# Summing the squared chunks of every RMS norm on GpSimd, with one matmul over the partitions

**Profiler page.** How to read it: one execution, slowest core, us unless ns; L and a number is a source line. 1 busy time by engine, 2 the same in 40 slices (tenths; PEclk the granted TensorE clock), 3 DMA queues, 4 the chain that set the end, 5 groups by cost and what they waited for, 6 DMA issues and landing times.

```text
span 5070.8 us, 74702 instructions; the slowest of 8 cores (5061.2 to 5070.8 us)
## 1 busy us (share of the span) xinstructions
PE 4905.5 (97%) x25328; PEld 2264.1 (45%) x25328; DVE 2408.4 (47%) x4930; ACT 1875.4 (37%) x3609; POOL 423.3 (8%) x805
## 2 busy tenths in 40 slices
PE   7999899999999999999999999999999999989998
PEld 3443444444444444444444444444444444444443
DVE  2255645454444545455454543545535454455422
ACT  2134633434234332434334343342433434263421
POOL 0010001010010100100000000100101010001000
PEclk9999999999999999999999999999999999999999
DMA  7453545364554645545455554545546354445253
GB/s 146 75 91 67 81 78 94 66 105 68 91 90 71 101 73 88 84 78 92 74 87 82 95 85 73 97 68 94 83 76 100 65 97 79 81 71 100 44 107 85
DMA packets 127603, 428.97 MB, mean 85 GB/s; under 512 B 14336, under 2 KB 14464, under 8 KB 127232
## 3 DMA queue, kind: packets, MB, share of 16 engines
q0 software_dynamic: 115344, 402.74, 48.8%
q1 hardware_dynamic: 11888, 21.45, 1.4%
HBM read 818.43 MB, written 8.39 MB: 163 GB/s over the span
## 4 chain that ended last, share of the span: by engine, by line
PE 91%; ACT 3%; DVE 3%; issue 1%; DMA 1%; SPq 0%; DVEq 0%; ACTq 0%; POOLq 0%
PE pf L484 46%; PE pf L509 24%; PE pm L571 9%; PE pm L914 4%; PE pm L723 2%; PE pm L435 1%; PE pm L831 1%; ACT scr L803 1%; PE pm L777 1%; PE pm L843 1%; DVE nF L412 1%; ACT L803 1%; PE pm L619 1%; DVE nM L412 1%; ACT L489 1%
## 5 line engine op out<-in xcount | busy, mean ns | idle before, releaser
L484 PE MATMUL pf<-nF,ringF 128*128 128x512 bf16 x11264 | 2564.8, 382 | 7.1 <-DMA ringF<-w_gu 4.0
L484 PEld LDWEIGHTS pf<-nF,ringF 128*128 128x128 bf16 x11264 | 1080.5, 98 | 1279.4 <-issue 74.3
L509 PE MATMUL pf<-aT,ringF 128*128 128x512 bf16 x5632 | 1277.7, 382 | 18.9 <-DVE hT L513 18.9
L492 DVE TENSOR_TENSOR aT<-pf,sgt 128x512 bf16<-128x512 f32 x704 | 485.2, 690 | 1124.1 <-PE pf L484 874.3
L489 ACT ACTIVATE sgt<-pf 128x512 f32<-128x512 f32 x704 | 418.2, 595 | 1207.5 <-PE pf L484 1034.8
L509 PEld LDWEIGHTS pf<-aT,ringF 128*128 128x128 bf16 x5632 | 545.3, 98 | 677.5 <-issue 48.8
L513 DVE SCALAR_TENSOR_TENSOR hT<-pf,hT 128x512 f32<-128x512 f32 x512 | 347.9, 689 | 624.6 <-PE pf L509 568.3
L571 PE MATMUL pm<-ringM,nM 128*128 128x512 bf16 x2048 | 488.4, 381 | 9.0 <-DVE nM L412 5.1
L156 POOL DMA_DIRECT2D ringF<-w_gu x352 | 186.1, 529 | 2326.5 <-PE pf L484 981.3
L571 PEld LDWEIGHTS pm<-ringM,nM 128*128 128x128 bf16 x2048 | 199.7, 98 | 259.0 <-issue 22.6
L489 ACT ACT_TABLE_LOAD x152 | 195.0, 1283 | 297.4 <-PE pf L484 295.3
(11 more groups left out here) (93 smaller groups left out, 3181.7 us busy)
## 6 DMA issues: line engine op xcount, KB each, us to landing
ringF<-w_gu POOLq DMA_DIRECT2D x352, 512.0 KB, 6.2
ringF<-w_d POOLq DMA_DIRECT2D x128, 704.0 KB, 7.3
ringM<-w_r POOLq DMA_DIRECT2D x128, 512.0 KB, 6.9
ringM<-w_o POOLq DMA_DIRECT2D x128, 256.0 KB, 8.4
ringM<-w_aq POOLq DMA_DIRECT2D x32, 512.0 KB, 7.2
hT<-xT SPq DMA_DIRECT2D x16, 512.0 KB, 13.8
yT<-hT SPq DMA_DIRECT2D x8, 1024.0 KB, 4.3
cs_t<-c_rope SPq DMA_DIRECT2D x16, 256.0 KB, 8.7
```

Of the source, the lines that this page charges most:

```text
L484: A('pe', lambda e, b=b, a=a, k=k: e.matmul(PF[b][:], ringF_t[:, off + a:off + a + 128], nF[:, sub, k, :], start=(k == 0), stop=(k == KC - ...
L492: A('dve', lambda e, b=b: e.tensor_tensor(out=aT[:, f, sub, :], in0=PF[b][:], in1=sg, op=ALU.mult), [('pf', b), ('sg', sub), ('sgq', 2 * s ...
L509: A('pe', lambda e, b=b, a=a, f=f: e.matmul(PF[b][:], ringF_t[:, off + a:off + a + 128], aT[:, f, sub, :], start=(f == 0), stop=(f == HF - ...
```

**Timings so far.**

| what | us |
| --- | --- |
| time, median of 3 (5071.03 to 5762.03) | 5072.72 |
| time of the profiled execution | 5072.34 |
| span of its slowest core (all cores 5061.2 to 5070.8) | 5070.8 |
| TensorE (PE) busy | 4905.5 (97%) |
| VectorE (DVE) busy | 2408.4 (47%) |
| ScalarE (ACT) busy | 1875.4 (37%) |
| GpSimd (POOL) busy, 805 instructions | 423.3 (8%) |
| chain that ended last: PE share | 91% |

**Reference program.**

```python
def rms_norm(x, w):
    xf = x.astype(jnp.float32)
    y = xf * lax.rsqrt(jnp.mean(xf * xf, axis=-1, keepdims=True) + NORM_EPS)
    return (y * w.astype(jnp.float32)).astype(x.dtype)

def swiglu(h, w_gate, w_up, w_down):
    return (jax.nn.silu(h @ w_gate) * (h @ w_up)) @ w_down

for l in range(DEPTH):                       # DEPTH 4, D_MODEL 1024, D_FF 2816
    h = h + 0.5 * swiglu(rms_norm(h, ffn1_norm[l]), ffn1_w_gate[l], ffn1_w_up[l], ffn1_w_down[l])
    u = rms_norm(h, mix_norm[l])
    ...                                      # window attention a and retention r from u @ w_in
    h = h + jnp.concatenate([a, r], axis=-1) @ w_out[l]
    h = h + 0.5 * swiglu(rms_norm(h, ffn2_norm[l]), ffn2_w_gate[l], ffn2_w_up[l], ffn2_w_down[l])
return rms_norm(h, final_norm)
```

**Modification.** In a stand-alone norm GpSimd adds the eight bf16 squares one after another into a float32 accumulator; the last add writes bf16, and one matmul with ones sums that over the partitions. The accumulator and the result lie in the last three chunks of the norm's own output (nF or nM). In a fed norm GpSimd adds squares 0 to 6, and two matmuls take that sum and square 7; its squares lie in nF in place of sgt. Steps are also dealt differently: the gaps between a norm's steps grow, its steps sit at other chunks of the down phase, and the boundary puts two fill steps, not one, ahead of its first matmul with ones. No PSUM bank is held between steps.

```diff
@@ -404,6 +404,18 @@
 
         sqc = dict(n=0)
 
+        def square_add(t, k, acc, an, out, on):
+            i = sqc['n'] % NSQ
+            sqc['n'] += 1
+            A('act', lambda e: e.activation(out=sqb[:, i, :], in_=hT[:, t, k, :], func=AF.Square), [('h', t, k)], [('sq', i)])
+            if k == 1:
+                p = (i - 1) % NSQ
+                A('pool', lambda e: e.tensor_tensor(out=acc, in0=sqb[:, p, :], in1=sqb[:, i, :], op=ALU.add), [('sq', p), ('sq', i)], an)
+            elif 1 < k < KC - 1:
+                A('pool', lambda e: e.tensor_tensor(out=acc, in0=acc, in1=sqb[:, i, :], op=ALU.add), an + [('sq', i)], an)
+            elif k == KC - 1:
+                A('pool', lambda e: e.tensor_tensor(out=out, in0=acc, in1=sqb[:, i, :], op=ALU.add), an + [('sq', i)], [on])
+
         def norm_fin(t, bank, bname, dst, dname, cbase, rstd, rname, each=None):
             A('act', lambda e: e.activation(out=rstd[:], in_=bank[:], func=AF.Ln, bias=NORM_EPS, scale=1.0),
               [bname], [rname])
@@ -415,38 +427,27 @@
                 if each is not None:
                     each(k)
 
-        def norm_steps(t, dst, dname, cbase, rstd, rname, m=1, fin_fn=None):
-            st = {}
+        def norm_steps(t, dst, dname, cbase, rstd, rname, hold, hname, m=1, fin_fn=None):
+            acc = hold[:, 1:3, :].rearrange("p a b -> p (a b)").bitcast(F32)
+            hn = [hname + (q,) for q in (5, 6, 7)]
+            an = hn[1:]
 
             def squares(ks):
                 for k in ks:
-                    i = sqc['n'] % NSQ
-                    sqc['n'] += 1
-                    st[k] = i
-                    A('act', lambda e, k=k, i=i: e.activation(out=sqb[:, i, :], in_=hT[:, t, k, :], func=AF.Square),
-                      [('h', t, k)], [('sq', i)])
-
-            def mms(ks):
-                if ks[0] == 0:
-                    st['b'] = nbM(hold=True)
-                b = st['b']
-                for k in ks:
-                    i = st[k]
-                    A('pe', lambda e, k=k, i=i, b=b: e.matmul(PM[b][:], onesd[:], sqb[:, i, :], start=(k == 0), stop=(k == KC - 1)),
-                      [('sq', i), 'onesd'], [('pm', b)])
+                    square_add(t, k, acc, an, hold[:, 0, :], hn[0])
 
             def fin():
-                b = st['b']
+                b = nbM()
+                A('pe', lambda e: e.matmul(PM[b][:], onesd[:], hold[:, 0, :], start=True, stop=True), [hn[0], 'onesd'], [('pm', b)])
                 if fin_fn is not None:
                     fin_fn(t, PM[b], ('pm', b))
                 else:
                     norm_fin(t, PM[b], ('pm', b), dst, dname, cbase, rstd, rname)
-                held.discard(b)
-
-            return [(8 * m, lambda: squares([0, 1, 2])),
-                    (8 * m, lambda: (mms([0, 1, 2]), squares([3, 4, 5]))),
-                    (8 * m, lambda: (mms([3, 4, 5]), squares([6, 7]))),
-                    (3 * m, lambda: (mms([6, 7]), fin())),
+
+            return [(12 * m, lambda: squares([0, 1, 2])),
+                    (12 * m, lambda: squares([3, 4, 5])),
+                    (24 * m, lambda: squares([6, 7])),
+                    (3 * m, fin),
                     (16 * m, lambda: None)]
 
         def ffn_norm_steps(l, which, half):
@@ -454,24 +455,30 @@
             for sub in range(2):
                 t = 2 * half + sub
                 out.append(norm_steps(t, lambda k, sub=sub: nF[:, sub, k, :], lambda k, sub=sub: ('nF', sub, k),
-                                      l * 24 + (0 if which == 0 else 16), rstdF, 'rstdF'))
+                                      l * 24 + (0 if which == 0 else 16), rstdF, 'rstdF', nF[:, sub, 5:8, :], ('nF', sub)))
             return out
 
         def ffn(l, which, half, nxt, feed=False):
             steps = []
-            def feed_buf(i):
-                return sgt[:, i // 2, (i % 2) * 256:(i % 2 + 1) * 256].bitcast(BF16)
-
             def feed_sq(dc, sub):
-                i = (2 * dc + sub) % 4
                 t = 2 * half + sub
-                A('act', lambda e, i=i: e.activation(out=feed_buf(i), in_=hT[:, t, dc, :], func=AF.Square),
-                  [('h', t, dc)], [('sgq', i)])
+                sq = nF[:, sub, dc % 2, :]
+                acc = nF[:, sub, 6:8, :].rearrange("p a b -> p (a b)").bitcast(F32)
+                an = [('nF', sub, 6), ('nF', sub, 7)]
+                A('act', lambda e: e.activation(out=sq, in_=hT[:, t, dc, :], func=AF.Square),
+                  [('h', t, dc)], [('nF', sub, dc % 2)])
+                if dc == 1:
+                    A('pool', lambda e: e.tensor_tensor(out=acc, in0=nF[:, sub, 0, :], in1=sq, op=ALU.add),
+                      [('nF', sub, 0), ('nF', sub, 1)], an)
+                elif 1 < dc < KC - 2:
+                    A('pool', lambda e: e.tensor_tensor(out=acc, in0=acc, in1=sq, op=ALU.add), an + [('nF', sub, dc % 2)], an)
+                elif dc == KC - 2:
+                    A('pool', lambda e: e.tensor_tensor(out=sq, in0=acc, in1=sq, op=ALU.add), an + [('nF', sub, dc % 2)], [('nF', sub, dc % 2)])
 
             def feed_mm(dc, sub):
-                i = (2 * dc + sub) % 4
-                A('pe', lambda e, i=i: e.matmul(PF[2 + sub][:], onesd[:], feed_buf(i), start=(dc == 0), stop=(dc == KC - 1)),
-                  [('sgq', i), 'onesd'], [('pf', 2 + sub)])
+                if dc >= KC - 2:
+                    A('pe', lambda e: e.matmul(PF[2 + sub][:], onesd[:], nF[:, sub, dc % 2, :], start=(dc == KC - 2), stop=(dc == KC - 1)),
+                      [('nF', sub, dc % 2), 'onesd'], [('pf', 2 + sub)])
 
             def gate_up(fc, f, sub, gi):
                 key = (l, which, half, 'gu', fc)
@@ -487,10 +494,10 @@
                 sg = sgt[:, sub, :]
                 if gi == 0:
                     A('act', lambda e, b=b: e.activation(out=sg, in_=PF[b][:], func=AF.Silu),
-                      [('pf', b)], [('sg', sub), ('sgq', 2 * sub), ('sgq', 2 * sub + 1)])
+                      [('pf', b)], [('sg', sub)])
                 else:
                     A('dve', lambda e, b=b: e.tensor_tensor(out=aT[:, f, sub, :], in0=PF[b][:], in1=sg, op=ALU.mult),
-                      [('pf', b), ('sg', sub), ('sgq', 2 * sub), ('sgq', 2 * sub + 1)], [('aT', f, sub)])
+                      [('pf', b), ('sg', sub)], [('aT', f, sub)])
                 if sub == 1 and gi == 1:
                     ringF.release(key)
 
@@ -525,10 +532,10 @@
                 pre = {}
                 if hf == 1 and nxt is not None:
                     a_, b_ = ffn_norm_steps(*nxt)
-                    for i, s in enumerate(a_):
-                        pre.setdefault(1 + i, []).append(s[1])
-                    for i, s in enumerate(b_):
-                        pre.setdefault(7 + i, []).append(s[1])
+                    for c, s in zip((0, 1, 2, 7, 7), a_):
+                        pre.setdefault(c, []).append(s[1])
+                    for c, s in zip((5, 6, 7, 12, 12), b_):
+                        pre.setdefault(c, []).append(s[1])
                 for dc in range(KC):
                     for sub in range(2):
                         def stp(hf=hf, dc=dc, sub=sub, chunk=chunk, ex=tuple(pre.get(chunk, ()))):
@@ -544,7 +551,7 @@
             return steps, feed_mm
 
         def mixer_norm(l, t):
-            return norm_steps(t, lambda k: nM[:, k, :], lambda k: ('nM', k), l * 24 + 8, rstdM, 'rstdM', m=1)
+            return norm_steps(t, lambda k: nM[:, k, :], lambda k: ('nM', k), l * 24 + 8, rstdM, 'rstdM', nM[:, 5:8, :], ('nM',))
 
         def mixer_body(l, t):
             steps = []
@@ -935,7 +942,7 @@
             norm_fin(t, bank, bname, lambda k: hT[:, t, k, :], lambda k: ('h', t, k), nl * 24, rstdF, 'rstdF', each=final_each(t))
 
         def final_steps(t):
-            out = norm_steps(t, None, None, 0, rstdF, 'rstdF', fin_fn=final_fin)
+            out = norm_steps(t, None, None, 0, rstdF, 'rstdF', nM[:, 5:8, :], ('nM',), fin_fn=final_fin)
             return out
 
         def run_stage(main, side, frac):
@@ -956,7 +963,7 @@
         def boundary(feed_mm, fins, fill):
             fill = [f for _, f in fill]
             n = len(fill)
-            cut = [0, min(1, n), min(4, n), n]
+            cut = [0, min(2, n), min(5, n), n]
             for f in fill[cut[0]:cut[1]]:
                 f()
             feed_mm(KC - 1, 0)
```

**Predicted.** TensorE was taken to bound the kernel: 5072.7 us, less 80 for 350 removed matmuls, plus 3 for adds at the start, gives 4996 us, range 4968 to 5040.

**Effect.** The kernel now needs 1.2% less time.

| | before | after |
| --- | --- | --- |
| time, median (4 executions each) | 5072.07 us | 5012.88 us (5004.14 to 5018.18) |
| ratio | | 0.9882, 95% interval [0.9863, 0.9902] |
| profiled execution: time | 5072.34 us | 5004.14 us |
| profiled execution: spans of the 8 cores | 5061.2 to 5070.8 us | 4995.5 to 5002.4 us |

The kernel is 1.2% faster by the medians. The medians of those cores are 5068.6 us before and 4998.8 us after, 69.8 us apart.

A forecast was written before the change was run, and what follows sets the result against it.

The forecast's parts named there:

- the 0.228 us: On TensorE: pipelined step of one 512-column matmul, from 11264 matmuls in 2564.8 us; 350 removed give 80 us.
- its lower figure, 76 us: On TensorE: gain from removing 350 matmuls with ones if each is worth 0.216 us.
- Faster by less than 2%: Whole kernel: time within 2% of before, chance 0.82; the forecast time was 4996 us against 5072.7.
- off the path, because the stand-alone sums get wider gaps before their matmul.: On GpSimd: 350 adds, 240 to 490 us, delay nothing except at the very start and perhaps small boundary waits.
- 3 us at the start: Before any weight matmul: two norms' last adds come after their last squares, adding about 3 us.
- The rival that did not come: GpSimd's in-order queue holds weight loads behind adds: 4 us wait at 52 norms, 5204 us; slower by over 2%, chance 0.05.

**Why the prediction was right in sum, and where its terms were off.**

**The main cause.** TensorE is busy for 993 of 1000 us in the steady part, so every matmul taken from its queue shortens the kernel. The change takes out 350, and putting just these back into the changed kernel, with adds and new steps kept, brought it to 5078.93 us, 1.0006 [0.9992, 1.0020] of the time before: the whole net gain of 59.2 us by the medians (69.8 us by the spans of the profiled executions) goes with them. With the adds in place these slots are worth 75.3 us by the spans, 0.215 us each, so the 0.228 us that the forecast took from the large group of matmuls was near and its lower figure, 76 us, was right; without any adds the same 350 are worth 62.1 us.

**The direction and the total.** Forecast were 4996 us, within 2%, range 4968 to 5040; measured 5012.88 us, and the profiled execution 5004.14. Faster by less than 2% was right. That the sum came so near is in part luck: two terms that it lacked, -42 and +34 us, nearly cancel (below).

**The step that failed: "off the path, because the stand-alone sums get wider gaps before their matmul."** The forecast put the adds on GpSimd at nothing but 3 us at the start. They are not off the path: with all adds left out the span is 34.0 us shorter. In two half stages with a long list of side steps the gap of 24 cost units ahead of a mixer norm's matmul holds too little TensorE work: a chain of seven adds needs 9.2 us, and TensorE idles up to 5.7 us for it, 16.6 us over four norms (6.2 before, for squares); behind the two waits of 5.6 us it runs its next matmuls at 0.44 us instead of 0.216. In nine half stages VectorE is behind: its scalings, slowed beside the adds, hold up the hT updates that free PSUM banks, and the down matmuls wait some 1.3 us each time. That both come from the adds is shown by the run without them, where no mixer norm waits and the wait for hT falls from 14.9 to 3.6 us. By half stages, 6.0 us lie at the start, 18.6 in the two with late sums, and 12.4 in eight with two norms beside their down phase (37 in all on one core; other half stages got a little longer). What curing one of the last two alone would save is not shown: with the adds kept but their sums read by nothing, the two half stages with late sums got 6.6 and 7.2 us shorter, others longer, and the span only 1.3 us shorter.

**The start was mis-sized.** Two chains of adds were priced at 3 us by their last adds. Measured, the first weight matmul starts 6.1 us later (42.34 for 36.26 us), and with the two first norms put back to matmuls the kernel was 6.3 us shorter. The reason is that the second norm's seven adds run one behind the other, 1.56 us apart, from its second square at 31.11 us to 41.80, while the squares, at 0.62 us each, were done by 35.74 us before; so the whole chain counts and not its end.

**What made up for it was not in the sum.** The new order of the steps, with no PSUM bank held, was taken as neutral. The changed kernel with no adds, and with the 350 matmuls put back, is 41.6 us faster than the kernel before by the spans, although its ratio, 0.9971 [0.9927, 1.0015], does not by itself exclude zero. A wait of 3.1 us of the down matmuls at each of six boundaries is gone there, and with it the slow matmuls behind it; in part it moved to the fed norms' matmuls (1.4 us before, 8.9 in that kernel, 13.4 in the changed one). Whether all of the 41.6 us comes from the order is not shown: in that kernel seven of the eight squares of a stand-alone norm are read by nothing, so they no longer wait for a buffer. By the spans, then, the gain of 70 us is made of three terms: slots -62, order of the steps and freed squares -42, adds +34, of which the last two nearly cancel. (Counted in another order, the adds cost 47 us with the 350 matmuls in place, and the slots are worth 75.) The forecast had the first nearly right, took the second as nothing and the third as 3 us. Why the slots are worth 62 us without adds and 75 with them stays open.

**The rival that did not come.** A slower kernel, 5204 us, was forecast if weight loads were held in GpSimd's queue behind adds. They were not: TensorE waited 4.0 us for gate and up weights before and 4.5 after, and 1.0 us for down weights after. GpSimd is 17% busy in all.

**What to carry to other kernels.**

On a full TensorE price a removed matmul by its pipelined slot (of 512 columns, here 0.215 us each with the adds in place and 0.18 without); then ask of the replacement not how busy its engine is but how long its chain is from the last input to the first use, at each place where it is used, the start above all. A serial chain of seven adds, one every 1.36 us, needs 9 us of other work on the consumer; where a step list gives it less, the consumer waits. Moving reductions to an idle engine also needs a look at which instructions of the neighbour run at that moment.

**What was not expected of the hardware.**

A GpSimd add (128 x 512, both inputs in SBUF) and VectorE's scaling slow each other: alone 1.157 and 0.746 us; side by side 1.36 and 10.77 / 8 = 1.35 us, and up to 1.655 us for one scaling. Only 34 of the 256 scalings into nF overlap an add, and they bring the mean to 828 ns. VectorE's product aT, which reads one input from PSUM, has a mean of 690 ns in both kernels, and the 16 of them that lie almost wholly beside an add take 692 ns. That agrees with the Trainium skill (GPSIMD Engine Reference, "1. Specifications"), by which GpSimd shares its SBUF interface with VectorE and contends with instructions that have two SBUF inputs; the scaling reads hT and rstd from SBUF. With the adds left out its mean is 746 ns.

A wait of 5.6 us on TensorE costs more than itself: the eight matmuls behind it ran at the lower of the two clock levels (granted clock 0.52) and took 3.52 us where eight take 1.89, another 1.6 us.
